# Background weight casts, late token rows and x turned on chip in a two-layer decoder kernel

## The chip, the cores and the metric

The kernel runs on the eight cores of one Trainium2 chip. Each core computes one of the eight sequences (4096 tokens of 1024 values) on its own; nothing is exchanged between cores. The metric is the device time in microseconds (us) of the slowest core, as the median of several executions.

## The reference

Two decoder layers. Layer 0 mixes tokens with gated linear attention, layer 1 with sliding-window attention; each layer then has a feed-forward part and a gated embedding. What is computed:

```python
for i in range(DEPTH):                                  # DEPTH = 2
    mix = gla_mixer(h, ...) if i == 0 else swa_mixer(h, ...)
    h = layer_norm(ALPHA * h + mix, ln1_g[i], ln1_b[i])
    u = relu(h @ mlp_w_up[i])                           # 1024 -> 4096
    h = layer_norm(ALPHA * h + (u * u) @ mlp_w_down[i], ln2_g[i], ln2_b[i])
    gate = sigmoid(h @ ple_w_gate[i] + ple_b_gate[i])
    h = h + gate * (p[i] @ ple_w_proj[i])
```

## The kernel before

**Tiling.** A core walks over 8 groups of 512 tokens; a group in one layer is a job. The order of the 16 jobs is groups 0 to 3 in layer 0, the same in layer 1, then pairs of groups, layer 0 and layer 1. A job has a part `pre` (mixer and first LayerNorm, `pre0` or `pre1`), a feed-forward part (`mlp`: eight weight units up, eight down; "part j" is that of job j, counted from 0) and a part `post` (second LayerNorm, gate, embedding). Two chains (`chain_stream(0)` and `(1)`) take the jobs in turn, each with its own buffers: `h0`/`h1` hold the token rows in float32 (four tiles of 128 tokens, 512 KiB each), `xT0`/`xT1` the same tokens transposed in bf16, the form that TensorE reads.

**Weights** come in units of 1 MiB (bf16) through two rings of three slots: `mring` for feed-forward units, `sring` for all others. Weights arrive as float32 (`ws`). On its first use a layer-0 unit is cast by a transfer on GpSimd's software queue (`mring<-ws`, `sring<-ws`, 2 MiB read, 1 MiB written) and written back as bf16 to `wsb`; later uses load that copy on SP's hardware queue (`mring<-wsb`, `sring<-wsb`). The 23 units of layer 1 are cast beforehand from memory to memory (`wsb<-ws`) by `caster` (line 609): cast i waits until feed-forward load number 18 + 2i has landed. Part j uses loads 16j to 16j + 15.

**Tokens.** `load_x` (line 648) fills `xT` for the first four groups with a casting transfer from `xt`, a copy of x that lies transposed in memory; later groups load a bf16 copy. `load_h` (line 656) loads the rows: for groups 0 and 1 once an early `sring` unit has landed, for the others directly behind `load_x` at the end of the job before in that chain. In layer 0 of groups 0 to 3 rows and `xT` are stored at the end (`spill`, line 666: `hs<-h`, `xs<-xT`) and come back for layer 1. The rows are first read when `wo_tile` adds the mixer's output to them.

**Order.** A small scheduler (`Sched`) lays out all operations before the program runs. It takes streams of operations with estimated costs and appends, one by one, the one that can start first to its engine's list; on the chip each engine runs its list in order and waits at semaphores. `also=[...]` makes an operation wait for another. A transfer is issued by its engine in the same list: SP's and POOL's transfers wait in line behind one another, and behind POOL's arithmetic. `copy_op` (line 692) may be put on ScalarE or VectorE.

Of the kernel before, what the change touches and what calls it, by code (L numbers as in the profile page):

```python
# [17 lines left out]
NT = G // 128  # L18
# [6 lines left out]
QSCALE = float(128 ** -0.5)  # L25
MLP = 1
CAST = 2.4e6
INF = 1e30


# [402 lines left out]
def build_nc(n_groups=8):  # L433
# [27 lines left out]
    with st:  # L461
# [62 lines left out]
        def O(eng, fn, reads, writes, cost, dma_key=None, fill=(), drop=(), after=(), also=(), tab=None):  # L524
            return Op([(eng, fn, cost)], reads, writes, dma_key, fill, drop, after, also, tab)
# [81 lines left out]
                    R.loaded = k + 1  # L607

        def caster():
            todo = [(18 + 2 * i, i, f"wsb{uid}", wsb_d[uid], ws_d[uid]) for i, uid in enumerate(bg)]  # L610
            for j in range(2, NJ):
                g, layer = job_of(j)
                if layer == 0 and g >= straight:
                    todo.append((16 * (j - 2) - 10, len(bg) + g, f"xtb{g}", xtb_d[g], xt_d[g]))
            for at, key, name, dst, src in sorted(todo, key=lambda e: e[0]):
                yield Until(lambda at=at: len(loads["mring"]) > at)
                yield O("pool", lambda h, dst=dst, src=src: h.dma_start(out=dst, in_=src), [], [name], CAST, dma_key=f"x{key}", also=[loads["mring"][at]])

# [18 lines left out]
        def p_loader():  # L637
            for j in range(NJ):
# [6 lines left out]
                yield O("pool", lambda h, layer=layer, g=g: h.dma_start(out=pT[:].rearrange("p k t -> p (k t)"), in_=pt_d[layer, g]), [], ["pT"], 5e5, dma_key="pT", also=late)  # L645
                state["pT"] = j + 1

        def load_x(c, g, layer=0):
            if layer == 1:
                yield O("sp", lambda h: h.dma_start(out=xT[c][:].rearrange("p k t -> p (k t)"), in_=xs_d[g]), [f"xs{g}"], xn(c), 1.05e6, dma_key=f"yT{c}")  # L650
            elif g < straight:
                yield O("pool", lambda h: h.dma_start(out=xT[c][:].rearrange("p k t -> p (k t)"), in_=xt_d[g]), [], xn(c), CAST, dma_key=f"xT{c}", also=loads["sring"][6:7] if g == 1 else ())
            else:
                yield O("sp", lambda h: h.dma_start(out=xT[c][:].rearrange("p k t -> p (k t)"), in_=xtb_d[g]), [f"xtb{g}"], xn(c), 1.05e6, dma_key=f"yT{c}")

        def load_h(c, g, layer=0):
            late = ()
            if g < 2 and layer == 0:
                yield Until(lambda: len(loads["sring"]) > 4 + 2 * g)
                late = loads["sring"][4 + 2 * g:5 + 2 * g]  # L660
            src = hs_d if layer else x_d
            for t in range(NT):
                yield O("sp", lambda h, t=t: h.dma_start(out=h_tok[c][:, t, :], in_=src[g * G + t * 128:g * G + (t + 1) * 128, :]), [f"hs{g}_{t}"] if layer else [], hn(c, t), 5e5, dma_key=f"h{c}_{t}", also=late)
            h_named.add(g)

        def spill(c, g):
            yield O("sp", lambda h: h.dma_start(out=xs_d[g], in_=xT[c][:].rearrange("p k t -> p (k t)")), xn(c), [f"xs{g}"], 1.05e6, dma_key=f"zT{c}")
# [1 line left out]
                yield O("sp", lambda h, t=t: h.dma_start(out=hs_d[g * G + t * 128:g * G + (t + 1) * 128, :], in_=h_tok[c][:, t, :]), hn(c, t), [f"hs{g}_{t}"], 5e5, dma_key=f"z{c}_{t}")  # L669

        h_named = set()


        def mmul(b, reads, n, f, after=()):
# [83 lines left out]
        def pre0(c, g):  # L758
# [154 lines left out]
            for t in range(NT):  # L913
                bo = yield from stage_cd(t)
                if t + 1 < NT:
                    yield from stage_ab(t + 1)
                if t == 1:
                    for half in range(2):
                        w2.append((yield from want(RS, 0, U["wo"] + half)))
                    yield Until(lambda: g in h_named)  # L920
# [158 lines left out]
        def post(c, j, g, layer):  # L1079
# [11 lines left out]
            for t in range(NT):  # L1091
# [24 lines left out]
                    state["pT_used"] = j + 1  # L1116
                if layer == 0:
                    yield copy_op(xnb[:, t, :], lambda t=t: h_tok[c][:, t, :], hn(c, t), [f"xnb{t}"], 1.4)
                    b = Bank()
                    def f3(h, b=b, t=t):  # L1120
                        for kc in range(8):
                            ins = h.transpose(psb[b.i][:, kc * 128:(kc + 1) * 128], xnb[:, t, kc * 128:(kc + 1) * 128], identb[:])
                        return ins
                    yield mmul(b, [f"xnb{t}", "identb"], 0.5, f3)
                    yield copy_op(xT[c][:, :, t * 128:(t + 1) * 128], lambda b=b: psb[b.i][:, 0:1024].rearrange("p (k i) -> p k i", k=8), [b], xn(c, [t]), 1.6, drop=[b])
# [5 lines left out]

        def chain_stream(c):
            g0, _ = job_of(c)
            if c:
                yield Until(lambda: len(loads["sring"]) > 6)
            yield from load_x(c, g0)
            for j in range(c, NJ, 2):
                g, layer = job_of(j)
# [18 lines left out]
        S.add(lnr_loader(), 4)  # L1157
        S.add(p_loader(), 5)
        S.add(caster(), 6)
        S.add(load_h(0, 0), 7)  # L1160
        S.add(load_h(1, 1), 8)
        S.run()
        S.op("sp", lambda h: None, reads=[f"y{c}_{t}" for c in range(2) for t in range(NT)])

# [37 lines left out]
```

How the kernel before makes its waits and increments, by code:

```python
    def emit_engine(self, eng, h, sems):  # L306
        for o in self.ops[eng]:
            for k, v in o.waits:
                h.wait_ge(sems[k], v)
            ins = o.fn(h)
            if o.token is not None:
                k, v = o.token
                ins.then_inc(sems[k], 16 if o.dma_key is not None else 1)
```

## Time and profile before

| what | value |
|---|---|
| median of 3 runs | 3296.27 us (3279.42 to 3306.20) |
| profiled execution: time | 3287.59 us |
| profiled execution: span of its slowest core (core 7) | 3286.1 us |
| spans of the eight cores | 3250.5 to 3286.1 us |
| TensorE busy | 3085.1 us (94%) |
| ScalarE, VectorE, GpSimd busy | 50%, 45%, 27% |
| DMA, hardware queue q1 and software queue q0 | 45.2% and 14.1% of 16 engines |

All rows are of core 7. Matmuls overlap one another, so a busy TensorE is not TensorE at its peak; what counts is where it sits idle and what ended that. PEclk is the granted TensorE clock as a share of full speed. "DMA share" is the busy share of the core's 16 DMA engines; `q1` is the queue that SP issues to, `q0` that of GpSimd. In names like `mring<-wsb` the target stands left of the arrow, buffer numbers are left out, and L680 is line 680 of the kernel before.

### The profile page before, as it was taken

Reading aid. Unit: us, or ns where it says so; the run is one execution under the profiler, and the core shown is the slowest. Engines: PE = TensorE matmul, PEld = TensorE weight load, DVE = VectorE, ACT = ScalarE, POOL = GpSimd, SP = SyncE. Lnnn points to the kernel's source line nnn. Section 1 sums busy time; section 2 is a strip of 40 time slices with the busy share of each in tenths; the row PEclk is TensorE's granted clock in tenths of the full one; section 3 lists DMA queues with packets and bytes.
Section 4 is the critical chain, followed back from the end, with each engine's and each line's share of the span. In section 5 each row is a group of like instructions: output and inputs, shape, how many; then the busy total and the mean of one; then the engine's idle time right before and its main releaser. Section 6 shows DMA issues by size and latency. Waiting matters only on the chain.

```text
span 3286.1 us, 46557 instructions; the slowest of 8 cores (3250.5 to 3286.1 us)
## 1 busy us (share of the span) xinstructions
PE 3085.1 (94%) x15712; PEld 1444.1 (44%) x15712; DVE 1465.1 (45%) x2583; ACT 1655.6 (50%) x2923; POOL 881.4 (27%) x554
## 2 busy tenths in 40 slices
PE   6887889789799999999999999999999999999998
PEld 2343435345344444444444444444444454444443
DVE  2533316326274462545435346544524445454624
ACT  3552544544445445444564645555463655555452
POOL 1222203213324141323214123141412215041412
PEclk9899999899899999999999999999999999999999
DMA  9999896866867536473544644454454634444442
GB/s 189 244 235 217 207 223 176 215 186 180 201 182 216 194 139 235 147 231 141 200 151 165 207 154 151 141 172 156 159 204 153 218 131 170 146 148 167 141 162 85
DMA packets 88936, 586.53 MB, mean 178 GB/s; under 512 B 10144, under 2 KB 10400, under 8 KB 28192
## 3 DMA queue, kind: packets, MB, share of 16 engines
q1 hardware_dynamic: 78192, 513.09, 45.2%
q0 software_dynamic: 10512, 70.46, 14.1%
q8 instruction: 131, 2.15, 0.3%
q14 instruction: 101, 0.83, 0.1%
HBM read 596.81 MB, written 85.46 MB: 208 GB/s over the span
## 4 chain that ended last, share of the span: by engine, by line
PE 81%; DMA 13%; DVE 2%; issue 2%; ACT 1%; POOL 0%; DVEq 0%; SPq 0%; ACTq 0%; POOLq 0%
PE ps L680 29%; PE ps L1065 25%; PE ps L687 12%; PE ps L1100 6%; DMA mring<-wsb 4%; DMA hs<-h 2%; DMA wsb<-sring 2%; PE ps L997 2%; DMA sring<-ws 2%; PE ps L1108 1%; PE ps L716 1%; PE ps L977 1%; DMA mring<-ws 1%; DMA bos<-lnr_sb 1%; PE ps L957 1%
## 5 line engine op out<-in xcount | busy, mean ns | idle before, releaser
L680 PE MATMUL ps<-xT,mring 128*128 128x512 bf16 x4096 | 931.5, 385 | 77.6 <-DMA mring<-wsb 63.0
L1065 PE MATMUL ps<-mring,hid 128*128 128x512 bf16 x4096 | 927.6, 380 | 23.6 <-DMA mring<-ws 20.7
L680 PEld LDWEIGHTS ps<-xT,mring 128*128 128x128 bf16 x4096 | 394.6, 99 | 571.0 <-issue 141.8
L1065 PEld LDWEIGHTS ps<-mring,hid 128*128 128x128 bf16 x4096 | 391.9, 98 | 483.3 <-issue 47.5
L734 POOL TENSOR_TENSOR h<-h,lnr_sb 128x1024 f32<-128x1024 f32 x128 | 306.1, 2396 | 844.2 <-ACT h L732 559.5
L687 PE MATMUL ps<-sring,xT 128*128 128x512 bf16 x2048 | 466.8, 384 | 14.0 <-DMA sring<-ws 9.7
L1050 ACT ACTIVATE tmpa<-ps 128x512 f32<-128x512 f32 x512 | 305.2, 597 | 263.1 <-PE ps L680 261.7
L740 DVE SCALAR_TENSOR_TENSOR h<-h,ps 128x512 f32<-128x512 f32 x256 | 174.2, 682 | 374.8 <-PE ps L1065 320.0
L687 PEld LDWEIGHTS ps<-sring,xT 128*128 128x128 bf16 x2048 | 200.0, 99 | 260.6 <-issue 34.1
L735 POOL TENSOR_TENSOR h<-h,lnr_sb 128x1024 f32<-128x1024 f32 x128 | 303.2, 2373 | 13.8 <-POOL h L734 0.4
L1051 ACT ACTIVATE hid<-tmpa 128x512 bf16<-128x512 f32 x450 | 284.2, 632 | 38.2
L680 PE MATMUL ps<-xT,sring 128*128 128x512 bf16 x1152 | 258.0, 384 | 13.6 <-DMA sring<-wsb 8.4
L1100 PE MATMUL ps<-sring,xT 128*128 128x512 bf16 x1024 | 238.8, 383 | 2.7 <-DVE xT L726 2.7
L985 POOL TENSOR_TENSOR ar<-ar,mask 128x512 bf16<-128x512 bf16 x56 | 66.6, 1190 | 481.0 <-ACT ar L984 481.0
L984 ACT ACTIVATE ar<-ps 128x512 bf16<-128x512 f32 x256 | 138.8, 604 | 111.7 <-PE ps L977 111.5
L699 ACT ACTIVATE lnv<-mv 128x1 f32<-128x1 f32 x128 | 25.6, 200 | 312.8 <-DVE mv L698 312.5
L696 DVE BATCH_NORM_STATS2 bst<-h 128x6 f32<-128x512 f32 x256 | 175.4, 689 | 14.5
L680 PEld LDWEIGHTS ps<-xT,sring 128*128 128x128 bf16 x1152 | 113.6, 99 | 153.3 <-issue 21.5
L732 ACT ACTIVATE h<-h,nmr,rstd 128x1024 f32<-128x1024 f32 x128 | 158.5, 1240 | 20.0 <-DVE xnb L705 14.8
L706 ACT ACTIVATE xnb<-h,nmr,rstd 128x1024 bf16<-128x1024 f32 x99 | 123.0, 1242 | 89.9 <-DVE nmr L703 88.9
L1011 DVE TENSOR_TENSOR xT<-ps,fbuf 64x512 bf16<-64x512 f32 x128 | 86.5, 685 | 177.2 <-ACT fbuf L1008 173.2
L1100 PEld LDWEIGHTS ps<-sring,xT 128*128 128x128 bf16 x1024 | 100.8, 99 | 124.9 <-issue 7.5
(114 smaller groups left out, 2720.2 us busy)
## 6 DMA issues: line engine op xcount, KB each, us to landing
mring<-wsb SPq DMA_DIRECT2D x240, 1024.0 KB, 5.9
sring<-wsb SPq DMA_DIRECT2D x126, 1024.0 KB, 6.7
lnr_sb<-lnr SPq DMA_DIRECT2D x32, 1024.0 KB, 6.9
wsb<-ws POOLq DMA_DIRECT2D x23, 1024.0 KB, 12.6
h<-x SPq DMA_DIRECT2D x32, 512.0 KB, 17.9
mring<-ws POOLq DMA_DIRECT2D x16, 1024.0 KB, 17.6
wsb<-mring SPq DMA_DIRECT2D x16, 1024.0 KB, 20.4
y<-h SPq DMA_DIRECT2D x32, 512.0 KB, 5.8
```

What stands on the lines that cost most here:

```text
L680: ins = h.matmul(ps[b.i][:], lhsT=wt[:, (m * 8 + kc) * 128:(m * 8 + kc + 1) * 128], rhs=xT[c][:, kc, :], start=(kc == 0), stop=(kc == 7))
L687: ins = h.matmul(ps[b.i][:], lhsT=xT[c][:, kc, t * 128:(t + 1) * 128], rhs=wt[:, kc * 512:(kc + 1) * 512], start=(kc == 0), stop=(kc == 7))
L696: yield O("dve", lambda h, hf=hf: h.bn_stats(out=bst[c][:, t, hf * 6:(hf + 1) * 6], in_=h_tok[c][:, t, hf * 512:(hf + 1) * 512]), hn(c, t, ...
L732: yield O("act", lambda h, t=t: h.activation(out=h_tok[c][:, t, :], in_=h_tok[c][:, t, :], func=AF.Identity, scale=rstd[c][:, t:t + 1], bi ...
L734: yield O("pool", lambda h, t=t: h.tensor_tensor(out=h_tok[c][:, t, :], in0=h_tok[c][:, t, :], in1=lnr[:, 0, :], op=ALU.mult), hn(c, t) + ...
L735: yield O("pool", lambda h, t=t: h.tensor_tensor(out=h_tok[c][:, t, :], in0=h_tok[c][:, t, :], in1=lnr[:, 1, :], op=ALU.add), hn(c, t) + [ ...
L740: return O("dve", lambda h: h.scalar_tensor_tensor(out=h_tok[c][:, t, sl], in0=h_tok[c][:, t, sl], scalar=ALPHA, in1=ps[b.i][:], op0=ALU.m ...
L984: yield O("act", lambda h, b=b, nb_=nb_: h.activation(out=blk(nb_), in_=ps[b.i][:], func=AF.Exp), [b], an(nb_), 0.6, drop=[b])
L1050: yield O("act", lambda h, b=b, i=i: h.activation(out=tmpa[i][:], in_=ps[b.i][:], func=AF.Relu), [b], [f"tmpa{i}"], 0.6)
L1051: fs = lambda h, i=i, mi=mi: h.activation(out=hid[:, mi, :], in_=tmpa[i][:], func=AF.Square)
L1065: ins = h.matmul(ps[b.i][:], lhsT=hid[:, kk, t * 128:(t + 1) * 128], rhs=wt[:, kc * 512:(kc + 1) * 512], start=(kk == 0), stop=(kk == 31))
L1100: ins = h.matmul(ps[b.i][:], lhsT=xT[c][:, kc, t * 128:(t + 1) * 128], rhs=wt[:, kc * 512:(kc + 1) * 512], start=(kc == 0), stop=(kc == 7))
```

## The change

Four edits, and the order that the scheduler makes of them.

1. Cast i of a layer-1 unit waits for feed-forward load 16(i // 8 + 1) + 8 + i % 8: loads 24 to 31, 40 to 47 and 56 to 62, the last eight of parts 1, 2 and 3.
2. The rows of a layer-0 group from 2 on go out once the fifth `sring` unit of its own `pre` has landed; those of group 0 at once, of group 1 behind the sixth unit of group 0. A stream `row_loader` issues them.
3. `xT` of groups 0 and 1 is made from the rows: each tile is copied to bf16 (`xnb`), turned by eight TensorE transposes and copied to `xT` (`turn_tile`, which `post` uses as well). The two casting transfers from `xt` are gone.
4. Chain 1 no longer waits for the seventh `sring` unit to begin.

```diff
-            todo = [(18 + 2 * i, i, f"wsb{uid}", wsb_d[uid], ws_d[uid]) for i, uid in enumerate(bg)]
+            todo = [(16 * (i // 8 + 1) + 8 + i % 8, i, f"wsb{uid}", wsb_d[uid], ws_d[uid]) for i, uid in enumerate(bg)]
...
+        def turn_tile(c, t):
+            b = Bank()
+            def f(h):
+                for kc in range(8):
+                    ins = h.transpose(psb[b.i][:, kc * 128:(kc + 1) * 128], xnb[:, t, kc * 128:(kc + 1) * 128], identb[:])
+                return ins
+            yield mmul(b, [f"xnb{t}", "identb"], 0.45, f)
+            yield copy_op(xT[c][:, :, t * 128:(t + 1) * 128], lambda: psb[b.i][:, 0:1024].rearrange("p (k i) -> p k i", k=8), [b], xn(c, [t]), 1.7, drop=[b])
...
+            elif g < DIRECT:                                       # in load_x; DIRECT = 2
+                yield Until(lambda: (g, 0) in h_named)
+                for t in range(NT):
+                    yield copy_op(xnb[:, t, :], lambda t=t: h_tok[c][:, t, :], hn(c, t), [f"xnb{t}"], 1.6)
+                    yield from turn_tile(c, t)
...
-            if g < 2 and layer == 0:
-                yield Until(lambda: len(loads["sring"]) > 4 + 2 * g)
-                late = loads["sring"][4 + 2 * g:5 + 2 * g]
+            if layer == 0 and g >= 1:
+                at = first_unit[(g, 0)] + (4 if g >= DIRECT else -3)
+                yield Until(lambda: len(loads["sring"]) > at)
+                late = loads["sring"][at:at + 1]
...
+                ended.add(j)
                 if j + 2 < NJ and job_of(j + 2) != (g, 1):
                     yield from load_x(c, *job_of(j + 2))
-                    yield from load_h(c, *job_of(j + 2))
+                    if job_of(j + 2)[1]:
+                        yield from load_h(c, *job_of(j + 2))
...
+        def row_loader():
+            for j in range(NJ):
+                g, layer = jobs[j]
+                if layer == 0:
+                    yield Until(lambda j=j: j < 2 or j - 2 in ended)
+                    yield from load_h(j % 2, g)
```

SP's queue at the head of part 1, where `post` of group 0 ends and `pre` of group 2 begins. Before (spill of the rows `hs<-h0`, rows of group 2 `h0<-x`, weight loads `<-wsb`):

```order
L604 DMA sring1<-wsb 128x4096
L663 DMA h0<-x 128x1024
L669 DMA hs<-h0 128x1024
L604 DMA sring2<-wsb 128x4096
L604 DMA mring0<-wsb 128x4096
L669 DMA hs<-h0 128x1024
L663 DMA h0<-x 128x1024
L667 DMA xs<-xT0 128x4096
L604 DMA mring1<-wsb 128x4096
L663 DMA h0<-x 128x1024
L604 DMA mring2<-wsb 128x4096
L663 DMA h0<-x 128x1024
```

and in the changed kernel:

```order
L605 DMA sring2<-wsb 128x4096
L605 DMA mring0<-wsb 128x4096
L692 DMA hs<-h0 128x1024
L690 DMA xs<-xT0 128x4096
L605 DMA mring1<-wsb 128x4096
L605 DMA mring2<-wsb 128x4096
L605 DMA mring0<-wsb 128x4096
L605 DMA mring1<-wsb 128x4096
L605 DMA sring0<-wsb 128x4096
L605 DMA sring1<-wsb 128x4096
L605 DMA sring2<-wsb 128x4096
L686 DMA h0<-x 128x1024 x4
```

The four row loads stood between the spill and the weight loads of the first half, each waiting for its tile's spill; now they stand together behind the `sring` loads of group 2's mixer.

POOL's queue at the same place: the casts `wsb<-ws` around the transposed x of group 2 (`xT0<-xt`) and the mixer's small copies (`ebl`). Before:

```order
L617 DMA wsb<-ws 32x16384
L735 TENSOR_TENSOR h0<-h0,lnr_sb 128x1024
L617 DMA wsb<-ws 32x16384
L645 DMA pT<-pt 128x1024
L652 DMA xT0<-xt 128x4096
L617 DMA wsb<-ws 32x16384 x2
L782 COPY ebl<-fbuf1 128x4
L617 DMA wsb<-ws 32x16384
L782 COPY ebl<-fbuf3 128x4
```

and in the changed kernel:

```order
L759 TENSOR_TENSOR h0<-h0,lnr_sb 128x1024
L646 DMA pT<-pt 128x1024
L667 DMA xT0<-xt 128x4096
L618 DMA wsb<-ws 32x16384 x2
L806 COPY ebl<-fbuf1 128x4
L806 COPY ebl<-fbuf3 128x4
L806 COPY ebl<-fbuf1 128x4
L806 COPY ebl<-fbuf3 128x4
```

Two casts ahead of `xT0<-xt` and one among the copies are gone from here. The next piece of the changed kernel stands further on, behind the mixer's gate products (`small_sb`), with LayerNorm products (`lnr_sb`):

```order
L852 TENSOR_TENSOR ar<-fbuf3,small_sb 128x512
L618 DMA wsb<-ws 32x16384 x3
L758 TENSOR_TENSOR h0<-h0,lnr_sb 128x1024
L759 TENSOR_TENSOR h0<-h0,lnr_sb 128x1024
L618 DMA wsb<-ws 32x16384
L758 TENSOR_TENSOR h0<-h0,lnr_sb 128x1024
L759 TENSOR_TENSOR h0<-h0,lnr_sb 128x1024
L618 DMA wsb<-ws 32x16384
L758 TENSOR_TENSOR h0<-h0,lnr_sb 128x1024
L759 TENSOR_TENSOR h0<-h0,lnr_sb 128x1024
```

Five casts of part 1 stand in this piece, and one follows.

TensorE in `pre` of group 0, where its chunks are worked off (`S_b`, `ar`). The rows with `identb,xnb` are new: tiles 0 and 1 of group 1.

```order
L892 MATMUL ps7<-S_b,ar 128x256
L900 MATMUL ps4<-ar 128x256 x2
L653 MATMUL ps0<-identb,xnb 128x128 x8
L891 MATMUL ps1<-ar 128x256
L892 MATMUL ps1<-S_b,ar 128x256
L891 MATMUL ps1<-ar 128x256
L892 MATMUL ps1<-S_b,ar 128x256
L891 MATMUL ps5<-ar 128x256
L892 MATMUL ps5<-S_b,ar 128x256
L891 MATMUL ps5<-ar 128x256
L892 MATMUL ps5<-S_b,ar 128x256
L653 MATMUL ps4<-identb,xnb 128x128 x8
```

Ahead of these transposes stand, on ScalarE, the copies of group 1's rows to `xnb`: the copy of tile 0 directly ahead of `rinv` of group 0's first chunk, those of tiles 1 and 3 ahead of the second chunk's.

## Rows read from the trace of the kernel before

**Rows 1.** Waits of TensorE, 0 to 1000 us: us in total, times, longest.
```profile
PE ps L680 <- DMA mring<-wsb: 60.0, 8, 17.0
...
PE ps L767 <- DMA xT<-xt: 15.5, 1, 15.5
...
PE ps L680 <- DMA sring<-wsb: 8.4, 1, 8.4
```

**Rows 2.** Stretches: length, busy us (instructions) by engine, clock, DMA share, GB/s.
```profile
0.00:350.00 350.00, 271.17 (x1356) 128.07 (x1357) 127.29 (x252) 144.93 (x300) 76.31 (x81) 0.92 0.99 223
440.00:560.00 120.00, 120.00 (x652) 59.16 (x651) 58.40 (x112) 58.53 (x124) 30.21 (x24) 0.99 0.68 186
592.00:680.00 88.00, 57.35 (x270) 25.59 (x268) 16.28 (x26) 35.20 (x55) 4.84 (x9) 0.84 0.97 220
1000.00:3000.00 2000.00, 1967.16 (x10099) 921.52 (x10097) 948.10 (x1655) 1062.34 (x1845) 571.34 (x325) 0.99 0.51 172
```

**Rows 3.** TensorE timeline: start, us, what [idle before and its end].
```profile
414.25 16.08 PE L680 MATMUL ps<-xT,mring 128*128 128x512 bf16 x64 [10.13 <-DMA mring<-wsb]
...
436.17 10.02 PE L680 MATMUL ps<-xT,mring 128*128 128x512 bf16 x32 [5.84 <-DMA mring<-wsb]
...
643.25 8.89 PE L680 MATMUL ps<-xT,mring 128*128 128x512 bf16 x32 [17.04 <-DMA mring<-wsb]
...
655.84 7.07 PE L680 MATMUL ps<-xT,mring 128*128 128x512 bf16 x32 [3.70 <-DMA mring<-wsb]
...
672.81 9.46 PE L680 MATMUL ps<-xT,mring 128*128 128x512 bf16 x32 [9.91 <-DMA mring<-wsb]
...
866.82 9.74 PE L680 MATMUL ps<-xT,mring 128*128 128x512 bf16 x32 [4.70 <-DMA mring<-wsb]
...
884.38 15.97 PE L680 MATMUL ps<-xT,mring 128*128 128x512 bf16 x62 [7.82 <-DMA mring<-wsb]
```

**Rows 4.** DMA queues on the page, whole span: packets, MB, share of 16 engines.
```profile
q1 hardware_dynamic: 78192, 513.09, 45.2%
q0 software_dynamic: 10512, 70.46, 14.1%
```

**Rows 5.** DMA, 592 to 680 us: queues; issues, KB, us to landing.
```profile
q1 hardware_dynamic: 2491, 13.86, 50.0%
q0 software_dynamic: 725, 5.41, 47.1%
...
mring<-wsb SPq DMA_DIRECT2D x5, 1024.0 KB, 29.1
wsb<-ws POOLq DMA_DIRECT2D x4, 1024.0 KB, 15.5
```

**Rows 6.** DMA, 440 to 560 us, the same columns.
```profile
q1 hardware_dynamic: 2493, 17.94, 44.6%
q0 software_dynamic: 209, 4.23, 23.4%
...
sring<-wsb SPq DMA_DIRECT2D x8, 1024.0 KB, 6.9
mring<-wsb SPq DMA_DIRECT2D x7, 1024.0 KB, 7.4
wsb<-ws POOLq DMA_DIRECT2D x4, 1024.0 KB, 10.9
```

**Rows 7.** Loads and casts of the bf16 weights issued from 440 to 800 us.
```profile
DMA to landing us min/median/max: 4.8/8.7/34.4
```

**Rows 8.** DMA issues, 60 to 100 us: row loads, KB, us to landing.
```profile
h<-x SPq DMA_DIRECT2D x4, 512.0 KB, 30.2
```

**Rows 9.** Group, whole span: row copies on ScalarE, busy us, mean ns.
```profile
L692 ACT CAST xnb<-h 128x1024 bf16<-128x1024 f32 x22 | 23.0, 1044 | 20.1 <-DVE h L1112 20.1
```

**Rows 10.** Timeline of TensorE, 60 to 130 us, columns as in group 3.
```profile
73.70 8.65 PE L687 MATMUL ps<-sring,xT 128*128 128x512 bf16 x32 [4.63 <-DMA sring<-ws]
...
89.05 1.01 PE L906 MATMUL ps<-identb,ar 128*128 128x128 bf16 x8 [2.35 <-DVE ar L900]
```

More of the change, by code:

```diff
@@ L27 @@
 CAST = 2.4e6
+DIRECT = 2
 INF = 1e30
@@ L650, in load_x @@
                 yield O("sp", lambda h: h.dma_start(out=xT[c][:].rearrange("p k t -> p (k t)"), in_=xs_d[g]), [f"xs{g}"], xn(c), 1.05e6, dma_key=f"yT{c}")
+            elif g < DIRECT:
[3 more added lines that the diff above has]
+                    yield from turn_tile(c, t)
             elif g < straight:
-                yield O("pool", lambda h: h.dma_start(out=xT[c][:].rearrange("p k t -> p (k t)"), in_=xt_d[g]), [], xn(c), CAST, dma_key=f"xT{c}", also=loads["sring"][6:7] if g == 1 else ())
+                yield O("pool", lambda h: h.dma_start(out=xT[c][:].rearrange("p k t -> p (k t)"), in_=xt_d[g]), [], xn(c), CAST, dma_key=f"xT{c}")
             else:
                 yield O("sp", lambda h: h.dma_start(out=xT[c][:].rearrange("p k t -> p (k t)"), in_=xtb_d[g]), [f"xtb{g}"], xn(c), 1.05e6, dma_key=f"yT{c}")
+        first_unit = {}
+        n = 0
+        for kind, j in turns:
+            if kind == "pre":
+                first_unit[jobs[j]] = n
+            n += 2 if kind == "post" else (5 if jobs[j][1] else 8)
         def load_h(c, g, layer=0):
             late = ()
-            if g < 2 and layer == 0:
-                yield Until(lambda: len(loads["sring"]) > 4 + 2 * g)
-                late = loads["sring"][4 + 2 * g:5 + 2 * g]
+            if layer == 0 and g >= 1:
+                at = first_unit[(g, 0)] + (4 if g >= DIRECT else -3)
+                yield Until(lambda: len(loads["sring"]) > at)
+                late = loads["sring"][at:at + 1]
             src = hs_d if layer else x_d
@@ L663, in load_h @@
                 yield O("sp", lambda h, t=t: h.dma_start(out=h_tok[c][:, t, :], in_=src[g * G + t * 128:g * G + (t + 1) * 128, :]), [f"hs{g}_{t}"] if layer else [], hn(c, t), 5e5, dma_key=f"h{c}_{t}", also=late)
-            h_named.add(g)
+            h_named.add((g, layer))
         def spill(c, g):
@@ L671, in build_nc @@
         h_named = set()
+        ended = set()
         def mmul(b, reads, n, f, after=()):
@@ L919, in pre0 @@
                         w2.append((yield from want(RS, 0, U["wo"] + half)))
-                    yield Until(lambda: g in h_named)
+                    yield Until(lambda: (g, 0) in h_named)
                 yield from stage_og(t, bo)
@@ L1118, in post @@
                     yield copy_op(xnb[:, t, :], lambda t=t: h_tok[c][:, t, :], hn(c, t), [f"xnb{t}"], 1.4)
[L1119 to L1125, printed above, removed]
+                    yield from turn_tile(c, t)
                 else:
@@ L1133, in chain_stream @@
             g0, _ = job_of(c)
-            if c:
-                yield Until(lambda: len(loads["sring"]) > 6)
             yield from load_x(c, g0)
@@ L1159, in build_nc @@
         S.add(caster(), 6)
-        S.add(load_h(0, 0), 7)
-        S.add(load_h(1, 1), 8)
+        def row_loader():
[4 more added lines that the diff above has]
+                    yield from load_h(j % 2, g)
+        S.add(row_loader(), 7)
         S.run()
```

## Prediction

> **What bounds the kernel now.** I read the waits of TensorE first. Of the first 1000 us it spends 60.0 us waiting for feed-forward weights that are reloaded from the bf16 copy (`mring<-wsb`, eight times), 15.5 for the first x tile and 8.4 for a reloaded weight of the small ring [rows 1]. The table of stretches shows where. From 0 to 350 us the 16 DMA engines are busy 0.99 of the time while TensorE is busy 271 of 350 us: the start is bound by transfers. From 592 to 680 DMA is again at 0.97 and TensorE works 57.35 of 88 us. Between the two, from 440 to 560, DMA is at 0.68 and TensorE is busy for all 120 us; and from 1000 to 3000 it is busy 1967 of 2000 us with DMA at 0.51 [rows 2]. So time can be won only before 1000 us, and there transfers come in bursts: too many at the head of a feed-forward part, room in its second half.
>
> TensorE's timeline names the bursts: seven waits at the heads of parts 1, 2 and 3 (at 414, 643 and 867 us and just behind), 10.13 + 5.84, 17.04 + 3.70 + 9.91 and 4.70 + 7.82 = 59.1 us [rows 3]. Behind a wait the matmuls also run slower: 32 of them take 7.07 us where the wait was short and 8.89 to 10.02 behind the longer ones. The granted clock of the stretch from 592 to 680 is 0.84, a mean between its levels of 2.4 and 1.2 GHz, against 0.99 from 440 to 560 [rows 2]. Counting 7.07 for each 32, the six slow groups lose 1.94 + 2.95 + 1.82 + 2.39 + 2.67 + 2.27 = 14.0 us. The three heads cost 73 us together.
>
> **Price of a transfer.** The software queue (casts) took 14.1% of the span for 70.46 MB, so 463 us, or 6.9 us of all 16 engines for each MiB written; the hardware queue 45.2% for 513.09 MB, or 3.04 us per MiB [rows 4].
>
> **The change part by part.** *Casts moved.* The 23 casts of layer-1 weights used to go out at every second feed-forward load of parts 1 to 3, wherever that fell; now eight (the last part seven) go out at the last eight loads of a part. From 592 to 680 the two queues took 47.1% + 50.0% of 88 us = 85 us, and a feed-forward load landed 29.1 us after its issue [rows 5]. Four casts were issued there, the last close to the end, so three count: 3 x 6.9 = 20.7 us leave. *Rows moved.* Four loads of 512 KiB stood there too, behind the spill of the same buffer; 2 x 3.04 = 6.1 us leave, and with them SP's waits for the spill, which held the weight loads behind them. 58 of 88 us remain, a share of 0.67, as in the stretch from 440 to 560, where TensorE lost nothing [rows 2]. The heads of parts 1 and 3 have the same make-up (part 3 without a load from x). I take 80% of the 73 us as won, 58.6: the spill still arrives in one piece, and the first two of the eight casts are tied to loads that go out before the first half is over. Bounds: half (36.6) and all (73).
>
> *Where the casts go.* From 440 to 560 DMA worked 0.68 x 120 = 82 us with four casts; a load landed in 7.4 us [rows 2, 6]. With eight casts and the rows it is 82 + 27.6 + 6.1 = 115 us of 120, or 101 if two casts are out before. A load that meets one more cast lands after about 7.4 + 6.9 = 14.3 us; the three slots of a ring hide two units, 2 x 7.07 = 14.1 us [rows 3]. That is the edge, so I charge 4 us for each of the three halves: 12 us lost. Bounds: nothing, and 17.5 each (the lightest of the three heads), 52.
>
> Packets tell the same: in this stretch 209 packets of q0 took 23.4% and 2493 of q1 44.6% of 120 us x 16 engines, 2.15 us against 0.34 us each [rows 6]. The Trainium skill, "DMA: Bandwidth & Descriptors", section "Queues, rings and completion order", says that a DMA engine serves its queue rows in turn, a packet at a time. By that rule a load beside a cast gets about one seventh of the engines until the cast is through; the trace's packet times agree, and the rule speaks against putting the casts beside the second half's loads. By it the loss is that of the first rival below.
>
> *Start.* Two casts of x go (13.8 us of a stretch at 0.99), the rows were loaded anyway. For group 0 the four row loads take 6.1 us of DMA instead of 6.9, then copies of 1.04 us and transposes of about 1.01 us for a tile [rows 9, 10] stand between them and the first projection: some 4 us later, behind the first weights, whose cast no longer queues behind x. I put it at nothing (bounds -4 to +1). For group 1 the copies stand on ScalarE inside the chain of group 0, the first of them directly ahead of `rinv`, for which VectorE and then TensorE wait. The rows go out when the weights of the projection at 73.70 have landed; the transpose that hangs on the first `rinv` ran at 89.05, 15.4 us later [rows 10], while four row loads issued in this stretch needed 30.2 us to land [rows 8]. Up to 14.8 us can be lost here. Against it stands the 8.4 us wait of [rows 1], which earlier transfers should remove. So -6.4 to +13.8; between ends about equally likely I take +4. The 64 new transposes, eight for 1.01 us, make 8 us on an engine that is idle for 79 of the 350 us: nothing.
>
> *After 1000 us.* The rows of groups 4 to 7 wait on SP until a small-ring load has landed. Behind them stand weight loads that need TensorE to use up that same unit first, or that have two units in hand: nothing, with +-6 us for the new order.
>
> **Sum.** 58.6 - 12 + 4 = 50.6 us. The profiled execution took 3287.6, so 3237. The median of the runs shown is 8.7 us higher; from it, 3245.7. I give 3245, since medians are compared.
>
> **Rivals.** *The second halves take it back.* Every load there meets casts; only half of the heads is won and 9 us is lost in each half: 36.6 - 27 + 4 = 14, time 3282. For it: 115 of 120 us and the packet times. Against: a cast goes out only when the load that it is tied to has landed, so casts space themselves, and four casts in this stretch cost TensorE nothing.
> *The casts slip.* The change does not do what it says: POOL's queue is in order, casts wait there behind LayerNorm work, and two of eight run into the next head. Then 13.8 of 20.7 us stay there and a third of the heads is won: 24.4 - 4 + 4 = 24, time 3272. Against: the seven last loads go out well before a part ends.
> *Slower: the loads starve.* From 440 to 560 a MiB of weights came every 120/15 = 8.0 us (seven and eight loads). With three slots a ring holds that pace while a load lands within 24 us. The gain of 62.6 is gone at 21 us a half, 2.6 us for each of eight units, so at a landing of 32 us. The longest in 440 to 800 us was 34.4 [rows 7]; were it the rule, (34.4/3 - 8.0) x 24 = 83 us would be lost and the time 3317. Against: that one landed in the burst.
> *All of it.* Heads fully won, no loss, 13.8 at the start: 87 us, 3209.
>
> **How the numbers follow.** Forecast 0.64 (own range 3216 to 3263, from gains of 33 to 80), second halves 0.12, slip 0.11, starving 0.07, all of it 0.06. A measurement of this kernel can tell about 1% (33 us) from no change. Faster by over 1%: 0.62 of the forecast and 0.06 make 0.68; slower by over 1% (above 3329): half of the starving case, 0.04; the rest, 0.28, within. The range reaches down to the last case and up to the second halves: 3208 to 3285.
>
> **What would show it.** Right: in the changed trace the waits for `mring<-wsb` before 1000 us sum to under 20 us, the three heads run at a DMA share near 0.7 and the second halves near 0.9; the start ends a few us earlier, with x transposes waiting on ScalarE. Wrong, if waits for `mring<-wsb` or `sring<-wsb` appear in the second halves, if casts are in flight when a next part begins, or if group 0's chain waits over 10 us for the rows of group 1.

## The result and the profile after

The changed kernel takes 3272.5 us (median of 6 runs, 3267.21 to 3282.54). Its ratio to the kernel before, run beside it, is 0.9935, 95% interval 0.9909 to 0.9962: 0.65% or about 21 us faster. Forecast were 3245 us, a gain of some 51. Ratios here compare runs of both kernels on one chip, without those in which the cores of a die were granted a lower clock; they are what counts, and the profiles show where the time went.

Cores of one execution differ by over 30 us, so two executions are compared by the median over eight cores. The view of the cores, of the kernel before:

```profile
die 0 (median of its cores): 3271.0 us, clock 0.977
die 1 (median of its cores): 3269.3 us, clock 0.977
```

and of the changed kernel:

```profile
die 0 (median of its cores): 3253.2 us, clock 0.980
die 1 (median of its cores): 3250.4 us, clock 0.982
```

The waits of TensorE from 0 to 1000 us in the changed kernel (its slowest core, 3; L704 and L1089 are the up and down matmuls, L680 and L1065 before), the counterpart of [rows 1]:

```profile
PE ps L1089 <- DMA mring<-wsb: 30.2, 5, 11.8
PE ps L653 <- ACT xnb L716: 29.4, 6, 8.5
PE ps L1089 <- DMA mring<-ws: 20.9, 4, 9.5
PE ps L704 <- DMA mring<-wsb: 8.0, 3, 5.0
PE ps L653 <- ACT rinv L916: 6.1, 1, 6.1
...
PE ps L711 <- DMA sring<-wsb: 3.3, 1, 3.3
```

In the kernel before, it was up matmuls that waited 60.0 us for `mring<-wsb` [rows 1]; now they wait 8.0 and down matmuls 30.2. The stretches of [rows 2], with the two second halves of parts 1 and 2 that the new times give:

```profile
0.00:350.00 350.00, 272.57 (x1401) 132.41 (x1402) 127.25 (x248) 152.12 (x306) 73.94 (x78) 0.93 0.94 216
592.00:680.00 88.00, 85.31 (x436) 39.72 (x434) 28.33 (x41) 55.02 (x95) 4.42 (x10) 0.98 0.73 201
1000.00:3000.00 2000.00, 1962.48 (x10063) 917.41 (x10062) 950.90 (x1656) 1063.50 (x1853) 567.30 (x326) 0.99 0.50 171
...
478.00:567.00 89.00, 81.15 (x446) 40.46 (x445) 44.65 (x100) 31.84 (x76) 22.60 (x15) 0.96 0.94 187
700.00:795.00 95.00, 80.81 (x441) 39.97 (x440) 43.54 (x95) 31.25 (x68) 22.32 (x15) 0.93 0.98 199
```

The head of part 2 is cured: from 592 to 680 us TensorE works 85.31 us where it worked 57.35, at a clock of 0.98 where it was 0.84. In return the second halves, in which it never paused [rows 2], lose 7.9 of 89 and 14.2 of 95 us, with DMA at 0.94 and 0.98. The timeline of TensorE names the waits:

```profile
556.85 5.71 PE L1089 MATMUL ps<-mring,hid 128*128 128x512 bf16 x16 [7.85 <-DMA mring<-wsb]
572.31 3.57 PE L704 MATMUL ps<-xT,mring 128*128 128x512 bf16 x8 [4.98 <-DMA mring<-wsb]
632.10 13.93 PE L704 MATMUL ps<-xT,mring 128*128 128x512 bf16 x56 [2.69 <-DMA mring<-wsb]
766.35 1.89 PE L1089 MATMUL ps<-mring,hid 128*128 128x512 bf16 x8 [2.34 <-DMA mring<-wsb]
785.71 9.08 PE L1089 MATMUL ps<-mring,hid 128*128 128x512 bf16 x32 [11.85 <-DMA mring<-wsb]
966.15 16.22 PE L1089 MATMUL ps<-mring,hid 128*128 128x512 bf16 x64 [6.94 <-DMA mring<-wsb]
```

Only the third of them lies where the heads waited before; the second is the first up matmul of part 2, whose weight was loaded beside the casts at the end of part 1. And the transfers of 700 to 800 us, where a load landed 23.7 us after its issue:

```profile
q0 software_dynamic: 304, 6.29, 48.6%
q1 hardware_dynamic: 1954, 14.28, 47.9%
...
mring<-wsb SPq DMA_DIRECT2D x9, 1024.0 KB, 23.7
wsb<-ws POOLq DMA_DIRECT2D x6, 1024.0 KB, 14.7
```

### The profile page after: what moved, and what is told of

Read it like the earlier page. It is cut to its first block, busy times and chain, and to the rows that moved or that the text cites. A ratio compares the mean times of both kernels' runs of the same rounds, so it can differ in the third digit from the quotient of the medians.

```text
span 3271.2 us, 46722 instructions; the slowest of 8 cores (3234.5 to 3271.2 us)
## 1 busy us (share of the span) xinstructions
PE 3087.3 (94%) x15776; PEld 1447.5 (44%) x15776; DVE 1463.1 (45%) x2583; ACT 1665.6 (51%) x2939; POOL 878.7 (27%) x552
## 3 DMA queue, kind: packets, MB, share of 16 engines
q0 software_dynamic: 10224, 68.36, 14.3%
## 4 chain that ended last, share of the span: by engine, by line
PE 81%; DMA 10%; DVE 3%; issue 3%; ACT 2%; SPq 0%; POOL 0%; DVEq 0%; ACTq 0%; POOLq 0%
PE ps L704 31%; PE ps L1089 23%; PE ps L711 12%; PE ps L1124 6%; DMA mring<-wsb 4%; PE ps L1021 2%; DMA h<-x 2%; DMA mring<-ws 1%; DMA wsb<-mring 1%; PE ps L1132 1%; PE ps L740 1%; PE ps L1001 1%; PE ps L981 1%; DMA xT<-xs 1%; DMA sring<-wsb 1%
## 5 line engine op out<-in xcount | busy, mean ns | idle before, releaser
L1089 PE MATMUL ps<-mring,hid 128*128 128x512 bf16 x4096 | 937.5, 383 | 53.0 <-DMA mring<-wsb 30.2
L704 PE MATMUL ps<-xT,mring 128*128 128x512 bf16 x4096 | 927.8, 383 | 30.7 <-DMA mring<-wsb 14.6
L1089 PEld LDWEIGHTS ps<-mring,hid 128*128 128x128 bf16 x4096 | 394.3, 99 | 523.0 <-issue 92.9
L704 PEld LDWEIGHTS ps<-xT,mring 128*128 128x128 bf16 x4096 | 393.5, 99 | 518.0 <-issue 87.4
L711 PE MATMUL ps<-sring,xT 128*128 128x512 bf16 x2048 | 460.9, 381 | 5.3 <-DMA sring<-wsb 3.3
L1075 ACT ACTIVATE hid<-tmpa 128x512 bf16<-128x512 f32 x452 | 284.5, 630 | 38.2 <-ACT tmpa L1074 1.1
L704 PE MATMUL ps<-xT,sring 128*128 128x512 bf16 x1152 | 254.6, 380 | 5.1 <-DMA xT<-xs 5.1
L1124 PE MATMUL ps<-sring,xT 128*128 128x512 bf16 x1024 | 237.5, 382 | 2.4 <-ACT xT L749 2.4
L704 PEld LDWEIGHTS ps<-xT,sring 128*128 128x128 bf16 x1152 | 112.9, 98 | 142.4 <-issue 7.5
L730 ACT ACTIVATE xnb<-h,nmr,rstd 128x1024 bf16<-128x1024 f32 x100 | 123.9, 1239 | 88.3 <-DVE nmr L727 87.6
## 6 DMA issues: line engine op xcount, KB each, us to landing
wsb<-ws POOLq DMA_DIRECT2D x23, 1024.0 KB, 14.1
```

The source lines that it names most:

```text
L704: ins = h.matmul(ps[b.i][:], lhsT=wt[:, (m * 8 + kc) * 128:(m * 8 + kc + 1) * 128], rhs=xT[c][:, kc, :], start=(kc == 0), stop=(kc == 7))
L711: ins = h.matmul(ps[b.i][:], lhsT=xT[c][:, kc, t * 128:(t + 1) * 128], rhs=wt[:, kc * 512:(kc + 1) * 512], start=(kc == 0), stop=(kc == 7))
L1075: fs = lambda h, i=i, mi=mi: h.activation(out=hid[:, mi, :], in_=tmpa[i][:], func=AF.Square)
L1089: ins = h.matmul(ps[b.i][:], lhsT=hid[:, kk, t * 128:(t + 1) * 128], rhs=wt[:, kc * 512:(kc + 1) * 512], start=(kk == 0), stop=(kk == 31))
L1124: ins = h.matmul(ps[b.i][:], lhsT=xT[c][:, kc, t * 128:(t + 1) * 128], rhs=wt[:, kc * 512:(kc + 1) * 512], start=(kc == 0), stop=(kc == 7))
```

## The experiments

Two theories stood at the beginning: that casts starve the loads of the second halves, and that the late rows, queued on SP ahead of weight loads, make those waits. All twelve runs stand in this table: the ratio to the kernel before, and the median of the eight spans of one execution against that of before (3269.3 us). light_casts computes other values in layer 1; it measures time and is no candidate.

| kernel | casts | rows | x turned | ratio, 95% interval | median span |
|---|---|---|---|---|---|
| the change | second halves | late | yes | 0.9935 (0.9909 to 0.9962) | -17.2 us |
| casts_only | second halves | as before | no | 0.9902 (0.9872 to 0.9933) | -29.0 |
| rows_only | as before | late | no | 0.9895 (0.9866 to 0.9923) | -29.4 |
| x_only | as before | as before | yes | 0.9968 (0.9947 to 0.9988) | -11.9 |
| casts_and_rows | second halves | late | no | 0.9917 (0.9888 to 0.9945) | -18.2 |
| rows_and_x | as before | late | yes | 0.9894 (0.9868 to 0.9920) | -31.3 |
| casts_and_x | second halves | as before | yes | 0.9903 (0.9871 to 0.9934) | -37.1 |
| light_casts | second halves, half the reading | late | yes | 0.9790 (0.9761 to 0.9818) | -63.0 |
| small_packets | second halves, short packets | late | yes | 1.0229 (1.0206 to 1.0252) | +81.6 |
| gaps | 2 early, 5 late in a part | late | yes | 0.9975 (0.9944 to 1.0006) | -13.7 |
| gaps_x_cast | as in gaps | late | no | 0.9969 (0.9949 to 0.9990) | -6.1 |
| heads_free | spaced, out of two heads | late | yes | 0.9921 (0.9889 to 0.9953) | -27.7 |
| casts_mixed | part 3 as before, else second halves | as before | yes | 0.9882 (0.9852 to 0.9912) | -44.1 |

### One edit alone, and two

casts_only is the kernel before with this line; rows_and_x is the changed kernel with the line put back:

```diff
-            todo = [(18 + 2 * i, i, f"wsb{uid}", ...
+            todo = [(16 * (i // 8 + 1) + 8 + i % 8, i, f"wsb{uid}", ...
```

> The kernel before with nothing changed but the places of the casts (the last eight feed-forward loads of parts 1 to 3); rows and x as before. Theory (the casts starve the loads of the second halves, the heads gain from the casts' leaving): the spill and the rows stay in the heads, so some 35 of the 59 us of waits there go, and some 45 us come back in the second halves: 0 to 15 us slower than before, waits for mring<-wsb between 450 and 600, 700 and 800 us of 30 us or more. Rival (the late rows, which stand ahead of weight loads in SP's queue, make the waits of the second halves): no such waits here, 25 to 40 us faster than before.

> The changed kernel with the casts back at every second feed-forward load; rows late and x turned on chip stay. Theory: heads gain only what rows and spill took there, 10 to 20 us of the 59, the second halves lose nothing (waits for weights between 700 and 800 us under 5 us), the start loses 3: 5 to 20 us faster than before, so about as fast as the changed kernel. Rival (late rows make the waits of the second halves): waits of 10 us or more between 700 and 800 us although only four casts lie there, and no gain.

Both theories missed the gain: each kernel is about 30 us faster than before, so a part of the change is worth at least as much as the whole (by the spans 12 to 14 us more; the intervals of the ratios overlap). casts_only gained what its rival gave, but not without waits in the second halves, and the rival of rows_and_x gave no gain at all. Without the moved casts, late rows make no wait in a second half, which takes the second theory away; and the moved casts alone lose half of the 45 us expected there (22, by the table of halves below). rows_only and x_only, and two of the changed kernel with one part put back, complete the picture (only the lines that name the difference are shown; rows_only and x_only also have the casts' line of before):

```diff
 rows_only, casts_and_rows (x of groups 0 and 1 and their rows as before):
-DIRECT = 2
+DIRECT = 0
...
 x_only, casts_and_x (rows from group 2 on as before, at the end of the chain's job):
-                    if job_of(j + 2)[1]:
+                    if True:
                         yield from load_h(c, *job_of(j + 2))
...
```

> The kernel before with late rows from group 2 on and nothing else. Theory (late rows let the scheduler place the next group's projections in the first half of a feed-forward part, so that the second half is shorter; spaced casts still fit): in parts 1 and 2 some 190 to 256 matmuls of projections stand in the first half and 64 to 128 in the second, against 160 and 160 before; the second half takes 84 to 95 us instead of 101 to 108, without waits there; 25 to 35 us faster than before. Rival (it was x turned on chip that brought the gain of late rows and x together): under 15 us faster.

> The kernel before with x of the first two groups made from their rows and nothing else. Theory (the start neither wins nor loses: transfers that go are replaced by waits for rows and copies): part 0 ends within 4 us of the kernel before, time within 8 us of it, projections 160 and 160 in the halves of parts 1 and 2. Rival 1 (copies on ScalarE hold the first group's chain): 5 to 14 us slower. Rival 2 (two casts of x less at a start that transfers bind): 6 to 10 us faster.

> The changed kernel with the start of the kernel before: x of groups 0 and 1 by casting transfer, their rows loaded where they were, the second chain's start as before; casts and late rows from group 2 on stay. Theory (turning x costs at the start): first feed-forward matmul 4 to 5 us earlier than in the changed kernel, part 0 ends near 348 us instead of 352, then all milestones move by the same 3 to 8 us, which stays: 24 to 30 us faster than before. Rival (the start's gain or loss is taken up by the next wait for a transfer, at the head of part 1): as fast as the changed kernel within 2 us.

> The changed kernel without its late rows: casts in the second halves and x of groups 0 and 1 turned on chip, rows from group 2 on loaded where they were. Theory (late rows and eight casts get in each other's way, since late rows put the next group's projections in the first half and so shorten the second): 160 and 160 matmuls of projections in the halves of part 1, second halves of 105 to 113 us, and 30 to 40 us faster than before, 10 to 20 us faster than the changed kernel. Rival (x turned on chip is what spoils the moved casts): as the changed kernel, 15 to 23 us faster than before.

rows_only and casts_and_x came as their theories have it, casts_and_rows as its rival: 1 us from the changed kernel in the median span, and not told apart from it by the ratios. Turning x made little difference: x_only won some 10 us, like its second rival, the other pairs nothing that the intervals tell apart. The casts win 29 us, the late rows 29, both together 18 (by the ratios 32, 35 and 27): it is these two that don't go together.

Two counts show why. The first is TensorE's idle time in parts 1 to 3. A second half runs from the first to the last down matmul of a part; the first half lies ahead of it, from the end of the part before, and holds the head. In us, the three parts together, worked out from the traces of all eight cores (median of the cores):

| casts | x turned | rows as before: first halves, second halves | late rows: first halves, second halves |
|---|---|---|---|
| spaced | no | 60.1, 3.0 | 39.6, 0.2 |
| spaced | yes | 56.2, 3.8 | 38.8, 0.6 |
| second halves | no | 15.1, 20.4 | 16.8, 28.9 |
| second halves | yes | 13.1, 18.2 | 14.2, 30.0 |

Moving the casts takes 43 to 45 us of idle time out of the first halves where the rows stand as before, but only 23 to 25 where they are late: late rows have by then relieved the same heads by 17 to 21. And it adds 14 to 17 us in the second halves with the rows as before, but 29 with late rows. Of the 33.5 us of idle time by which the two edits fall short of their sum, 18 to 22 lie in the heads and 11 to 15 in the second halves.

The second count shows what late rows change in the second halves. It is TensorE's matmuls with a weight of the small ring (the projections of the next group's `pre`), by the first and second halves of parts 1 and 2: length, busy us and count, clock, DMA share, GB/s. The kernel before:

```profile
348.00:468.00 120.00, 35.59 (x159) 0.93 0.91 214
468.00:576.00 108.00, 36.10 (x162) 1.00 0.63 179
576.00:704.00 128.00, 35.51 (x159) 0.89 0.88 207
704.00:805.00 101.00, 36.02 (x163) 1.00 0.58 172
```

casts_only (its core 3):

```profile
343.00:445.00 102.00, 35.57 (x159) 1.00 0.79 210
445.00:558.00 113.00, 37.59 (x163) 0.98 0.88 204
558.00:654.00 96.00, 35.99 (x160) 1.00 0.89 237
654.00:757.00 103.00, 35.86 (x161) 1.00 0.90 206
```

rows_only (its core 3):

```profile
340.00:472.00 132.00, 54.70 (x247) 0.97 0.89 227
472.00:558.00 86.00, 16.82 (x75) 1.00 0.75 191
558.00:681.00 123.00, 44.13 (x190) 0.92 0.83 193
681.00:775.00 94.00, 28.89 (x131) 1.00 0.73 199
```

The changed kernel:

```profile
352.00:478.00 126.00, 58.53 (x256) 0.99 0.76 210
478.00:567.00 89.00, 14.63 (x64) 0.96 0.94 187
567.00:700.00 133.00, 56.89 (x256) 0.96 0.73 204
700.00:795.00 95.00, 14.30 (x64) 0.93 0.98 199
```

Before, and with the casts alone, about 160 of these matmuls stand in each half. With late rows about 256 stand in the first half and 64 in the second (in part 2 of rows_only 192 and 128): 96 matmuls of 0.23 us (58.53 / 256), some 22 us of work, have changed sides. The first half is relieved of waits and filled with work; the second half of part 1 falls from 108 to 86 us with hardly a pause in it (rows_only), but still takes its eight feed-forward units. Eight casts beside them (seven in part 3) cost less in the second halves of casts_only (4.7, 6.5 and 7.7 us of idle time in parts 1, 2 and 3, medians of the cores) than in those of the changed kernel (8.7, 11.4 and 10.5); the difference is least in part 3, where both orders hold 64 of these matmuls. That it is the late rows that move the order is shown by the runs with and without them; which wait of the scheduler's plan does it was not tried, and that the shorter stretch makes the casts dearer is argued from these counts, since no run changed its length alone.

### The weight of the casts, with the order held

```diff
-            ... f"wsb{uid}", wsb_d[uid], ws_d[uid]) for i, uid in enumerate(bg)]
+            ... f"wsb{uid}", wsb_d[uid], wsb_d[UNITS[0]["up"] + i % 8]) for i, uid in enumerate(bg)]
```

> The changed kernel, every instruction in its place, but a background cast copies a bf16 unit of layer 0 from memory to memory (1 MiB read) in place of the float32 unit of layer 1 (2 MiB read), so layer 1 computes with other weights; only the weight of the casts changes. Theory (eight casts of 8 us do not fit into a second half of 90 us that also takes ten loads): a copy takes 3 to 4 us of the 16 engines, loads beside it land within 12 us, the waits of the second halves (7.9, 5.0, 2.3, 11.9 and 6.9 us) fall under 8 in all, and the slow clock behind them goes: 40 to 50 us faster than before, 25 to 30 faster than the changed kernel. Rival (the new order itself, with the projections in the first half, makes the waits; the casts only happen to lie there): waits and time as in the changed kernel within 8 us.

The order of instructions on every engine is that of the changed kernel, so this run answers what the table of edits can't: whether, in this order, it is the weight of the casts that makes the waits. From 480 to 570 us, the stretch with its columns as in [rows 2], the cast queue, and the landing of loads, in the changed kernel:

```profile
480.00:570.00 90.00, 79.47 (x435) 39.39 (x433) 44.76 (x100) 32.36 (x71) 25.46 (x16) 0.96 0.96 185
q0 software_dynamic: 272, 6.29, 57.1%
mring<-wsb SPq DMA_DIRECT2D x8, 1024.0 KB, 14.4
```

and in light_casts:

```profile
480.00:570.00 90.00, 89.07 (x508) 45.08 (x506) 49.43 (x102) 41.88 (x83) 39.39 (x21) 1.00 0.65 211
q0 software_dynamic: 192, 6.29, 22.0%
mring<-wsb SPq DMA_DIRECT2D x9, 1024.0 KB, 7.1
```

Six MiB of casts took 57.1% of 90 us, 8.6 us each; as copies 3.3 us. Loads land in half the time, and TensorE no longer pauses. The whole is 63 us faster than before in the median of the cores, beyond the theory's 40 to 50, and the rival falls:

```profile
die 0 (median of its cores): 3196.7 us, clock 0.987
die 1 (median of its cores): 3212.7 us, clock 0.986
```

The lengths of the halves, worked out from the traces of all eight cores (medians of the start of the first and the end of the last down matmul of a part):

| us | part 1: first, second half | part 2 | part 3 | all three |
|---|---|---|---|---|
| before | 113.7, 114.5 | 126.3, 101.0 | 123.4, 82.6 | 661.5 |
| casts_only | 101.7, 114.1 | 100.3, 111.4 | 108.8, 94.9 | 631.2 |
| rows_only | 131.5, 83.8 | 119.5, 93.4 | 117.5, 82.4 | 628.1 |
| the change | 126.3, 90.4 | 126.5, 91.1 | 106.1, 99.7 | 640.1 |
| light_casts | 124.3, 78.1 | 125.3, 78.1 | 105.0, 87.6 | 598.4 |
| casts_mixed | 100.4, 113.4 | 99.7, 109.0 | 118.3, 82.4 | 623.2 |

The change against light_casts: 12.3, 13.0 and 12.1 us in the second halves, 37.4 together, and 4.3 in the three first halves. That is the price of these casts against copies in the same places; the copies leave 1.7 us of idle time in the three second halves.

### Shorter packets

```diff
-                yield O("pool", lambda h, dst=dst, src=src: h.dma_start(out=dst, in_=src), ...
+                yield O("pool", lambda h, dst=dst, src=src: h.dma_start(out=dst.rearrange("p (s e) -> s p e", s=2), in_=src.rearrange("p (s e) -> s p e", s=2)), ...
```

> The changed kernel, but each background cast walks over its unit in two halves of the columns, so that no piece is longer than 8 KB read and 4 KB written; same places, same bytes. Theory (the loads starve because a DMA engine serves one packet of each queue in turn, and a cast's packets are some six times as long): packets of the software queue become shorter and more, loads beside casts land after about 15 us instead of 24 to 29, the waits of the second halves fall from 37 us to under 15, and the time falls by 20 to 30 us against the changed kernel. Rival (the engines' capacity is the limit, so how it is shared changes nothing): landings and waits as in the changed kernel, time within 5 us of it; worse where more packets cost more engine time.

Packets became shorter and loads landed sooner, as the theory has it; the time went the other way. From 490 to 570 us, queues and landings:

```profile
q0 software_dynamic: 9919, 3.83, 30.3%
q1 hardware_dynamic: 793, 5.76, 20.4%
...
wsb<-ws POOLq DMA_DIRECT2D x6, 1024.0 KB, 58.7
mring<-wsb SPq DMA_DIRECT2D x5, 1024.0 KB, 11.2
```

What GpSimd waited for, from 490 to 700 us:

```profile
POOL wsb L618 <- issue: 68.3, 3, 36.2
```

Packets of the casts shrank to 386 bytes on average (3.83 MB in 9919; 23 KB in the changed kernel, 6.29 MB in 272), far below the 4 KB intended. In the same stretch of the changed kernel a cast took 15.6 us and a load 16.9; here 58.7 and 11.2. But the two queues kept the engines busy for 51% of this stretch (30.3 + 20.4), there for 95% (54.6 + 40.7), so loads met less traffic as well as shorter packets: which of the two brought them in sooner, the run does not show. GpSimd stood for up to 36.2 us at the issue of a cast; the LayerNorm work behind it in its queue came late, SP stood 32.2 us for that work, and the weight loads behind it in SP's line were late too: part 2 began with a wait of 27.8 us. As a test of whether casts starve the loads by the length of their packets it is spoiled by these effects, so that question stays open.

### Other places for the casts

```diff
 gaps, gaps_x_cast:
+            spots = [16 * p + o for p in (1, 2, 3) for o in (2, 3, 9, 10, 11, 13, 14)][:20] + [66, 67, 68]
+            turn = list(range(13)) + [21, 22] + list(range(13, 21))
+            todo = [(spots[turn.index(i)], ...
 heads_free:
+            spots = [18, 20, 22, 24, 26, 28, 30, 32, 33, 34, 41, 42, 44, 45, 46, 48, 50, 56, 57, 58, 60, 61, 62]
+            todo = [(spots[i], ...
```

(`turn` puts casts 21 and 22 ahead of cast 13.)

> The changed kernel with the casts tied to feed-forward loads 2, 3, 9, 10, 11, 13 and 14 of parts 1 to 3 (20 of them) and to loads 2, 3, 4 of part 4 (three), where the traces so far leave room: behind a part's first loads, and five instead of eight in the second half. Theory (eight casts do not fit into a second half of 90 us, five do): no wait over 4 us in second halves, the waits of the heads stay at 10 to 20 us in all as in the changed kernel; 40 to 55 us faster than before. Rival (a cast costs its 7 to 9 us wherever it lies before 1000 us, as TensorE then has no slack): as fast as late rows and x with spaced casts, 31 us faster than before.

> The same places of the casts and late rows, but x of groups 0 and 1 by casting transfer as before. Theory (the start is worth nothing either way): within 5 us of the kernel with x turned. Rival (turning x costs the 4 us that were charged, or wins some 7): the difference shows at the end of part 0 and stays.

> The changed kernel with the casts tied to feed-forward loads 18, 20, 22, 24, 26, 28, 30, 32, 33, 34, 41, 42, 44, 45, 46, 48, 50, 56, 57, 58, 60, 61 and 62: spaced as in the kernel before, but those that lay in the heads of parts 2 and 3 moved behind them. Theory (late rows and x with spaced casts, 31 us faster, still wait 15 us at the head of part 2 and 11 at that of part 3, behind casts): these waits fall under 8 in all, second halves with five or six casts lose under 8: 35 to 48 us faster than before. Rival (as with the casts put into gaps, what one head wins the next stretch loses): 15 to 31 us faster.

gaps_x_cast is within 2 us of gaps, as expected; gaps itself won less than even its rival gave it, and heads_free came as its rival. In gaps, the casts behind loads 2 and 3 went out together (at 362.5 and 363.0 us in part 1), and the load beside them took 25 us; with the three of part 4 the waits moved to 853 us (14.1) and 1061 us (17.3). In heads_free the head of part 2 waited 8.9 us in place of 15.0, and the second half of part 2 got a new wait of 5.9. With late rows, nothing tried beats plain spacing.

The last run follows from the counts. Without late rows the second halves of parts 1 and 2 are long and take eight casts each, in part 1 without loss, in part 2 for 10 us (101.0 to 111.4 in casts_only); part 3 is followed by a layer-1 `pre`, its second half is short in every order (82.6 us before), so its seven casts go back to every second load:

```diff
+            todo = [(16 * (i // 8 + 1) + 8 + i % 8 if i < 16 else 18 + 2 * i, i, f"wsb{uid}", ...
```

> As the kernel without late rows, but the seven casts of part 3 go back to every second feed-forward load, since its second half is short in every order (82 us before, 64 matmuls of projections in it). Theory: the second half of part 3 wins back the 12 us that it lost to seven casts, its head loses up to the 12.5 us that it waited before: 25 to 45 us faster than before, within 10 us of the kernel with all casts in second halves. Rival (part 3's head now stands without rows and spill of other groups and hides the spaced casts): 40 to 50 us faster.

Of the kernels that compute the result it has the lowest ratio, 0.9882, and the shortest median span; its interval overlaps those of most others. The second half of part 3 falls from 94.9 us (casts_only) to 82.4 as expected, and its first half grows by 9.5. Against the changed kernel it is a further 0.5% by the ratios (0.9882 / 0.9935; their intervals just touch), 27 us by the spans. Its waits for feed-forward weights before 1000 us:

```profile
PE ps L704 <- DMA mring<-wsb: 17.3, 4, 8.6
PE ps L1089 <- DMA mring<-ws: 13.6, 3, 6.5
```

## Why the prediction was wrong

**Heads: right.** 58.6 us were forecast from three heads. In the change they keep one wait, 2.7 us, of 59.1 [rows 3], and a new one of 5.0 at the start of part 2; the clock of the stretch at part 2 went from 0.84 to 0.98, and the idle time of the three first halves fell from 60.1 to 14.2 us. By the lengths: the three parts take 661.5 - 640.1 = 21.4 us less, and without the 37.4 that the casts cost in second halves it would be 58.8. That is a remainder, so its closeness to 58.6 is in part luck; the size is right.

**Where the casts go: mis-sized.** This is the step that failed: "I charge 4 us for each of the three halves: 12 us lost". It measured 12 to 13 us a half, 37.4 in all, within the bounds given (nothing to 52) but three times the value taken: 25 of the 33 us that lie between the gain forecast (50.6) and that of the median core (17.2). Three inputs of the term were taken from the order before. The stretch was counted as 120 us [rows 2]; in the changed order the second halves of parts 1 and 2 are some 90 us long, because late rows carry three fifths of their projections (96 of 160) into the first half, and that of part 3 was short before (82.6). A cast was priced at 6.9 us from the whole span [rows 4]; from 480 to 570 it took 8.6. The crowded stretch of before had it already: 47.1% of 88 us for 5.41 MB are 8.0 us per MiB [rows 5]. And a load beside one cast was to land after 14.3 us, hidden but for the edge; it landed after 14.4 in part 1, but after 23.7 in part 2, where the trace shows casts and loads at 0.98 of the engines.

Late rows stood in the sum as 6.1 us of transfers only; that they also shorten the stretch which takes the casts was not in it. They are not the whole of the miss: with the rows as before (casts_only) the second halves still lose 22.3 us by their lengths, nearly twice the 12 that were charged, and with late rows 37.4.

The order of the changed kernel could be read beforehand; the forecast looked at GpSimd's and at the start of TensorE's, not at which projections stand between the down matmuls.

**Packets.** The rule cited from the Trainium skill ("DMA: Bandwidth & Descriptors", "Queues, rings and completion order": a packet of each queue in turn) was weighed as speaking against the change and then given 0.12 as the first rival. The trace agrees with it: from 700 to 800 us a q0 packet took 48.6% x 1600 / 304 = 2.6 us, a q1 packet 0.39, and four loads issued beside casts there landed only 0.9 to 2.5 us after a cast had. The run with shorter packets, which should have tested it, could not. The rival's total, 14 us of gain, is near the measured 21, but not by its own sum: it gave back half of the heads and 9 us a half, where in fact the heads were won as forecast and 12.5 lost. The second rival's time, 3272 us, is the measured one by luck: casts did not slip behind LayerNorm work, as it has it (see the signs below).

**Start: no effect that the runs agree on.** A gain of 4 us was counted (not a cost, as the expectation of gaps_x_cast has it). The trace shows the step as described: tiles wait for rows and copies, 29.4 us for `xnb` where 15.5 went to `xT<-xt` [rows 1], and a wait of 6.1 for `rinv` behind the copies on ScalarE, while the wait of 8.4 for `sring<-wsb` is gone. The end of part 0 (median of the cores) with x turned against without it: x_only -4.8, casts_and_x -2.3, rows_and_x -1.1, the change +1.6, gaps +2.9. The signs differ, and light_casts and small_packets, whose start has the same instructions as that of the change, end part 0 3.5 and 5.5 us ahead of it: this lies within what one execution can tell. By the ratios turning x is worth something alone (0.9968), and nothing beside either other edit.

**After 1000 us: within the bounds.** Of a lead of 20.8 us at the end of part 3 (1006.9 against 986.1 us, medians of the cores) the change keeps 17.2: 3.6 lost, where 0 +-6 was given; no run shows why. With 25 in the second halves and some 5 at the start (0.7 us later, not 4 earlier) this makes up the 33 us.

**Signs.** Of those named as right, the DMA share came (0.73 in the head of part 2, 0.94 and 0.98 in second halves), but waits for `mring<-wsb` sum to 38.2 us (30.2 + 8.0), not under 20. Of those named as wrong two came: waits in second halves, and a cast issued at 786.1 us that landed at 797.3, when part 3 had begun (795.1). The third, a wait of over 10 us of group 0's chain for the rows of group 1, came in pieces: between 89 and 107 us TensorE stood 6.1, 4.1, 0.8 and 4.6 us ahead of group 1's transposes. The casts did not slip for GpSimd's sake, as the second rival has it: but for the first of part 2 they left when their load had landed, and that was late. Starving as in the slower rival (a landing of 32 us) was not reached; the longest landings in second halves of parts 1 and 2 were 29.9 and 29.3 us.

## What to carry to other kernels

Two edits that each relieve the same stretch cannot be added: after the first, count again what is left to relieve, what stands in the stretch that the second one fills, and how long that stretch still is. Where a scheduler lays out the order, read from the new order how many units and how much other work the receiving stretch holds, and compare its transfers with that length. A run that changes only the weight of the moved work, with every instruction in place, tells its price from that of the new order.

## What was not expected of the hardware

Casts cost more of the engines' time where loads crowded them: before, 7.0 us of the 16 engines per MiB at a DMA share of 0.68 [rows 6] and 8.0 at 0.97 [rows 5]; in the second halves of the change, at 0.96 and 0.98, 8.6 and 8.1 (57.1% of 90 us and 48.6% of 100 us for 6.0 MiB each). A copy of bf16 to bf16 of the same number of bytes written took 3.3. And a view of the same bytes in two column halves cut the casts' packets from 23 KB to 386 bytes, made a cast last 58.7 us and held GpSimd's queue at the issue.
